# Third mixer of a decoder trunk: mask, scale and maximum in one VectorE operation, half a block of keys left out, another order of work

## The diff under test

- Queries' cosines and rotation matrix take a factor of -1, so the scores come out negated; masks are +1e30 instead of -1e30, the sink is stored negated, and ScalarE's exponential takes `scale=-1.0`.
- One `tensor_tensor_reduce` scales, adds the mask and takes the minimum, starting from the sink, for each of the four rows; the `tensor_reduce` goes. ScalarE waits for each row and not for the whole unit.
- In even units, the first block's scores, exponentials, transposes and products leave out 128 keys (`swa_keys`).
- In even units VectorE copies the second head's transposed weights in place of ScalarE (`second`).
- In the last three slots the early output steps come before the products.
- GpSimd: the fourth unit's multiplication and the sixth unit's sink move into the middle of panel 15's split; the fifth unit's sink moves ahead of that panel.

```diff
-def weights_gpsimd(pool, k, n):
+def weights_gpsimd(pool, k, n, between=None):
...
     for at in range(0, words, PIECE):
+        if between is not None and at >= words // 2:
+            between()
+            between = None
...
+def swa_keys(m, blk):
+    return P if m == 0 and blk == 0 else 0
...
-        if 3 <= v:
-            ev.append(("pv", v - 3, 0))
-        if v >= 0:
-            for _ in range(SWA_FILL[v]):
-                ev.append(("early", fill // 2, fill % 2))
-                fill += 1
+        products = [("pv", v - 3, 0)] if 3 <= v else []
+        steps = [("early", (fill + i) // 2, (fill + i) % 2) for i in range(SWA_FILL[v])] if v >= 0 else []
+        fill += len(steps)
+        ev += steps + products if v >= 16 else products + steps
         if 2 <= v < 18:
-            ev.append(("turn", v - 2, 0))
-        if 2 <= v < 18:
-            ev.append(("high", v - 2, 0))
+            ev += [("turn", v - 2, 0), ("second", v - 2, 0), ("high", v - 2, 0)]
...
         if un:
-            pe.wait_ge(k.s("swa_masked"), 4 * un)
+            pe.wait_ge(k.s("swa_max"), 4 * un)
...
-                key = max(n - 1, 0) * P
-                mm = pe.matmul(k.ps[:, 5 + a, blk * 256:(blk + 1) * 256], b.q[rows, t, n * P:(n + 1) * P],
-                               b.kt[rows, t // 4, key:key + 256], start=True, stop=True)
+                key, count = max(n - 1, 0) * P, 256 - skip
+                mm = pe.matmul(k.ps[:, 5 + a, blk * 256 + skip:(blk + 1) * 256], b.q[rows, t, n * P:(n + 1) * P],
+                               b.kt[rows, t // 4, key:key + count], start=True, stop=True)
...
-                for kh in range(2):
+                for kh in range(swa_keys(un % 2, blk) // P, 2):
                     at = (2 * blk + kh) * P
                     mm = pe.transpose(k.ps[:, (7, 4)[a], at:at + P], s[:, a, blk, kh * P:(kh + 1) * P], k.c("ident"))
...
-            for kh in range(2):
-                chunk = max(n - 1, 0) + kh
+            k0 = swa_keys(m, blk) // P
+            for kh in range(k0, 2):
+                chunk = max(n - 1, 0) + kh - k0
...
-        act.wait_ge(k.s("swa_max"), un + 1)
-        for a in range(2):
-            for blk in range(2):
-                row, n = s[:, a, blk, 0:257], 2 * a + blk
-                act.activation(row, row, ACT.Exp, bias=b.neg[:, m, n:n + 1], accum_out=b.sum[:, m, n:n + 1]
-                               ).then_inc(k.s("swa_exp"), 1)
+        for blk in range(2):
+            for a in range(2):
+                row, n = s[:, a, blk, swa_keys(m, blk):257], 2 * blk + a
+                act.wait_ge(k.s("swa_max"), 4 * un + n + 1)
+                act.activation(row, row, ACT.Exp, bias=b.neg[:, m, n:n + 1], scale=-1.0,
+                               accum_out=b.sum[:, m, n:n + 1]).then_inc(k.s("swa_exp"), 1)
...
-        for a in range(2):
+        for a in range(2 if un % 2 else 1):
             act.wait_ge(k.s(f"swa_turned{a}"), un + 1)
-            act.activation(b.pt[:, un % 2, a, :], k.ps[:, (7, 4)[a], :], ACT.Copy).then_inc(k.s(f"swa_pt{a}"), 1)
+            skip = swa_keys(un % 2, 0)
+            act.activation(b.pt[:, un % 2, a, skip:], k.ps[:, (7, 4)[a], skip:], ACT.Copy).then_inc(k.s(f"swa_pt{a}"), 1)
...
-                dve.scalar_tensor_tensor(s[:, a, blk, 0:256], k.ps[:, 5 + a, blk * 256:(blk + 1) * 256],
-                                         b.fq[:, f:f + 1], b.mask[:, 256 * (m + blk):256 * (m + blk) + 256],
-                                         ALU.mult, ALU.add).then_inc(k.s("swa_masked"), 1)
+                dve.tensor_tensor_reduce(s[:, a, blk, skip:256], k.ps[:, 5 + a, blk * 256 + skip:(blk + 1) * 256],
+                                         b.mask[:, 256 * (m + blk):256 * (m + blk + 1) - skip], b.fq[:, f:f + 1],
+                                         s[:, a, blk, 256:257], ALU.add, ALU.min, b.neg[:, m, n:n + 1]
+                                         ).then_inc(k.s("swa_max"), 1)
         if un:
             inverse(un - 1)
-        dve.wait_ge(k.s("swa_masked"), 4 * un + 4)
-        dve.wait_ge(k.s("swa_sunk"), un + 1)
-        dve.tensor_reduce(b.neg[:, m].rearrange("p (a b) -> p a b", a=2), s[:, :, :, 0:257], AX.X, ALU.max,
-                          negate=True).then_inc(k.s("swa_max"), 1)
+    def second(un, _):
+        if un % 2 == 0:
+            if un >= 2:
+                dve.wait_ge(k.s("swa_pv"), un - 1)
+            dve.wait_ge(k.s("swa_turned1"), un + 1)
+            skip = swa_keys(0, 0)
+            dve.tensor_copy(b.pt[:, 0, 1, skip:], k.ps[:, 4, skip:]).then_inc(k.s("swa_pt1"), 1)
...
+def swa_between(pool, k, panel):
+    def between():
+        swa_weighted(pool, k, 3)
+        swa_sunk(pool, k, 5)
+    return between if panel == 15 else None
...
     elif panel == 14:
         for un in (1, 2):
-            sunk(un + 1)
-            weighted(un)
+            swa_sunk(pool, k, un + 1)
+            swa_weighted(pool, k, un)
+        swa_sunk(pool, k, 4)
     elif panel == 15:
-        for un in range(3, 16):
-            if un < 15:
-                sunk(un + 1)
-            weighted(un)
+        for un in range(4, 16):
+            if 4 < un < 15:
+                swa_sunk(pool, k, un + 1)
+            swa_weighted(pool, k, un)
```

More of the change, by code:

```diff
@@ L2204, in score @@
                 rows = slice(64 * a, 64 * a + 64)
-                n = 2 * m + blk
-                key = max(n - 1, 0) * P
-                mm = pe.matmul(k.ps[:, 5 + a, blk * 256:(blk + 1) * 256], b.q[rows, t, n * P:(n + 1) * P],
-                               b.kt[rows, t // 4, key:key + 256], start=True, stop=True)
+                n, skip = 2 * m + blk, swa_keys(m, blk)
+                key, count = max(n - 1, 0) * P, 256 - skip
+                mm = pe.matmul(k.ps[:, 5 + a, blk * 256 + skip:(blk + 1) * 256], b.q[rows, t, n * P:(n + 1) * P],
+                               b.kt[rows, t // 4, key:key + count], start=True, stop=True)
         mm.then_inc(k.s("swa_scored"), 1)
@@ L2243, in pv @@
                                    b.vt[:, chunk, 64 * head:64 * head + 64], b.pt[:, m, a, at:at + P],
-                                   start=kh == 0, stop=kh == 1)
+                                   start=kh == k0, stop=kh == 1)
         mm.then_inc(k.s("swa_pv"), 1)
@@ L2328, in swa_vector @@
     dve.wait_ge(k.s("mixer_landed"), 64)
-    for cos, perm, g in ((b.cos_k, b.perm_k, k.p("swa_k_norm")), (b.cos_q, b.perm_q, k.p("swa_q_norm"))):
-        dve.tensor_scalar(cos, b.cos, g, None, ALU.mult).then_inc(k.s("swa_setup"), 1)
-        dve.tensor_scalar(perm, b.perm, g, None, ALU.mult).then_inc(k.s("swa_setup"), 1)
+    for cos, perm, g, sign in ((b.cos_k, b.perm_k, k.p("swa_k_norm"), 1.0), (b.cos_q, b.perm_q, k.p("swa_q_norm"), -1.0)):
+        dve.tensor_scalar(cos, b.cos, g, sign, ALU.mult, ALU.mult).then_inc(k.s("swa_setup"), 1)
+        dve.tensor_scalar(perm, b.perm, g, sign, ALU.mult, ALU.mult).then_inc(k.s("swa_setup"), 1)
     norm_vector(dve, k, 4)
@@ L2377, in score @@
         dve.wait_ge(k.s("swa_fq"), t // 4 + 1)
+        dve.wait_ge(k.s("swa_sunk"), un + 1)
         for blk in range(2):
             for a in range(2):
-                f = 8 * t + 2 * (2 * m + blk) + a
-                dve.scalar_tensor_tensor(s[:, a, blk, 0:256], k.ps[:, 5 + a, blk * 256:(blk + 1) * 256],
-                                         b.fq[:, f:f + 1], b.mask[:, 256 * (m + blk):256 * (m + blk) + 256],
-                                         ALU.mult, ALU.add).then_inc(k.s("swa_masked"), 1)
+                f, n, skip = 8 * t + 2 * (2 * m + blk) + a, 2 * blk + a, swa_keys(m, blk)
+                dve.tensor_tensor_reduce(s[:, a, blk, skip:256], k.ps[:, 5 + a, blk * 256 + skip:(blk + 1) * 256],
+                                         b.mask[:, 256 * (m + blk):256 * (m + blk + 1) - skip], b.fq[:, f:f + 1],
+                                         s[:, a, blk, 256:257], ALU.add, ALU.min, b.neg[:, m, n:n + 1]
+                                         ).then_inc(k.s("swa_max"), 1)
         if un:
             inverse(un - 1)
-        dve.wait_ge(k.s("swa_masked"), 4 * un + 4)
-        dve.wait_ge(k.s("swa_sunk"), un + 1)
-        dve.tensor_reduce(b.neg[:, m].rearrange("p (a b) -> p a b", a=2), s[:, :, :, 0:257], AX.X, ALU.max,
-                          negate=True).then_inc(k.s("swa_max"), 1)
+    def second(un, _):
[5 more added lines that the diff above has]
+            dve.tensor_copy(b.pt[:, 0, 1, skip:], k.ps[:, 4, skip:]).then_inc(k.s("swa_pt1"), 1)
     def low(un, _):
@@ L2396, in low @@
                                      ALU.mult, ALU.add).then_inc(k.s("swa_y_split"), 1)
-    do = {"tile": tile_, "normed": normed, "rope": rope, "rope_k": rope, "score": score, "scale": last, "low": low}
+    do = {"tile": tile_, "normed": normed, "rope": rope, "rope_k": rope, "score": score, "scale": last, "low": low,
+          "second": second}
     for what, i, o in swa_events():
@@ L2401, in swa_vector, with swa_sunk @@
             do[what](i, o)
```

(48 more changed lines are left out.)

## What the kernel has to compute

```python
q = _partial_rope(_rmsnorm(q, q_norm), cos, sin)
k = _partial_rope(_rmsnorm(k, k_norm), cos, sin)
...
scores = jnp.einsum('bnqhgd,bnkhd->bnhgqk', qb, kw) * (hd ** -0.5)
...
mask = (diff >= 0) & (diff < WINDOW) & (kpos[:, None, :] >= 0)
scores = jnp.where(mask[None, :, None, None], scores, -jnp.inf)
m = jnp.maximum(jnp.max(scores, axis=-1, keepdims=True), sink)
p = jnp.exp(scores - m)
denom = jnp.sum(p, axis=-1, keepdims=True) + jnp.exp(sink - m)
o = jnp.einsum('bnhgqk,bnkhd->bnqhgd', p / denom, vw).reshape(bsz, s, nq)
return o.astype(h.dtype) @ w_out
```

## The kernel as it stood

| | before |
|---|---|
| device time, median of 3 runs (lowest to highest) | 1797.73 us (1797.21 to 1797.99) |
| the profiled execution's own time, and its span | 1797.72 us, 1795.5 us |
| PE / PEld / DVE / ACT / POOL busy over the span | 98% / 60% / 65% / 63% / 68% |
| granted TensorE clock | 1.00 |
| PE / DVE / ACT / POOL busy, 989 to 1000 us | 9.71 / 7.76 / 10.11 / 9.16 of 11 us |
| 1000 to 1010 us | 8.60 / 9.51 / 8.38 / 5.78 of 10 us |
| 1010 to 1030 us | 20.00 / 17.78 / 18.14 / 11.47 of 20 us |
| 1030 to 1040 us | 8.98 / 9.18 / 9.27 / 5.21 of 10 us |
| 1040 to 1048 us | 6.22 / 0.99 / 4.65 / 2.89 of 8 us |

### Its profile

One profiled execution on the slowest core, in us unless ns is written; L12 is line 12 of the kernel. 1 busy time (PEld: TensorE's weight loads), 2 busy tenths in 40 slices (PEclk: granted clock), 3 DMA queues, 4 the chain that ended last, 5 costly groups with the idle time before them and its releaser, 6 DMA issues.

```text
span 1795.5 us, 25084 instructions
## 1 busy us (share of the span) xinstructions
PE 1754.2 (98%) x8752; PEld 1086.2 (60%) x8752; DVE 1166.7 (65%) x1884; ACT 1130.1 (63%) x1582; POOL 1220.6 (68%) x1776
## 2 busy tenths in 40 slices
PE   7989999999999999999999999999999999999999
PEld 4546666655565556666666666666667766566665
DVE  6886777138988855777237857774267777577720
ACT  8887666456887667666464877665444444866641
POOL 7847777876545467777875658777864444577785
PEclk9999999999999999999999999999999999999999
DMA  7333444444222235444442024444432232244443
GB/s 267 105 95 129 151 143 144 160 149 130 87 90 83 95 94 176 141 151 145 153 138 94 25 71 146 148 146 147 158 118 83 71 95 71 95 158 146 144 157 122
DMA packets 64636, 225.38 MB, mean 126 GB/s; under 512 B 7808, under 2 KB 8192, under 8 KB 64128
## 3 DMA queue, kind: packets, MB, share of 16 engines
q1 hardware_dynamic: 63936, 221.79, 37.5%
q10 hardware_dynamic: 576, 2.01, 0.3%
HBM read 221.57 MB, written 2.10 MB: 125 GB/s over the span
## 4 chain that ended last, share of the span: by engine, by line
PE 75%; DVE 12%; ACT 6%; issue 5%; POOL 1%; DMA 1%; SPq 0%; DVEq 0%; ACTq 0%; POOLq 0%
PE psum L295 22%; PE psum L305 21%; PE psum L337 12%; PE psum L341 12%; PE psum L1807 2%; DVE psum L1593 1%; PE psum L2207 1%; ACT w_big L250 1%; ACT psum L1462 1%; PE psum L2242 1%; DVE arena L1990 1%; DVE psum L1678 1%; DVE arena L1581 1%; DVE arena L1640 1%; DVE arena L1988 1%
## 5 line engine op out<-in xcount | busy, mean ns | idle before, releaser
L266 POOL TENSOR_TENSOR w_rest<-w_panel,w_big 128x256 bf16<-128x256 f32 x1660 | 1169.4, 742 | 526.1 <-ACT w_big L250 526.1
L295 PE MATMUL psum<-x_big,w_big 128*128 128x512 f32 x2248 | 658.1, 426 | 9.3 <-ACT x_big L387 6.9
L305 PE MATMUL psum<-x_rest,w_rest 128*128 128x512 bf16 x2248 | 555.9, 382 | 1.7 <-DVE x_rest L483 1.7
L250 ACT ACTIVATE w_big<-w_panel 128x1024 fp32r<-128x1024 f32 (+1 forms) x415 | 418.2, 1032 | 172.7 <-PE psum L341 99.5
L295 PEld LDWEIGHTS psum<-x_big,w_big 128*128 128x128 f32 x2248 | 418.3, 189 | 132.5 <-issue 25.4
L305 PEld LDWEIGHTS psum<-x_rest,w_rest 128*128 128x128 bf16 x2248 | 188.6, 98 | 283.1 <-issue 102.2
L701 DVE SCALAR_TENSOR_TENSOR psum<-ffn_raw,params,psum 128x512 f32<-128x512 f32 x352 | 264.5, 751 | 7.2 <-ACT psum L655 1.0
L693 DVE TENSOR_TENSOR ffn_raw<-psum,rstd 128x512 f32<-128x512 f32 x176 | 121.3, 691 | 139.0 <-PE psum L305 121.3
L655 ACT ACTIVATE psum<-ffn_raw,params 128x512 f32<-128x512 f32 x176 | 137.4, 782 | 101.7 <-DVE ffn_raw L693 101.3
L337 PE MATMUL psum<-g_big,w_big 128*128 128x512 f32 x704 | 199.3, 423 | 0.0
L547 DVE SCALAR_TENSOR_TENSOR x_resid<-psum,x_resid 128x512 f32<-128x512 f32 x64 | 43.8, 688 | 224.7 <-PE psum L341 216.6
(11 more groups left out here) (263 smaller groups left out, 1814.5 us busy)
## 6 DMA issues: line engine op xcount, KB each, us to landing
w_panel<-in_up SPq DMA_DIRECT2D x176, 512.0 KB, 3.2
w_panel<-in_dn SPq DMA_DIRECT2D x64, 448.0 KB, 3.1
w_panel<-in_ssd_in SPq DMA_DIRECT2D x41, 512.0 KB, 3.6
w_panel<-in_dn SPq DMA_DIRECT2D x32, 512.0 KB, 3.2
w_panel<-in_hgrn_in SPq DMA_DIRECT2D x32, 512.0 KB, 3.6
w_panel<-in_lru_in SPq DMA_DIRECT2D x18, 512.0 KB, 3.3
w_panel<-in_ssd_out SPq DMA_DIRECT2D x16, 512.0 KB, 3.5
w_panel<-in_swa_in SPq DMA_DIRECT2D x12, 512.0 KB, 3.6
```

The costliest lines, as they stand in the source:

```text
L250: act.activation(k.w1[:, slot, 0:words], k.w[:, slot, 0:words], ACT.Copy, scale=(SHIFT - 1) / SHIFT).then_inc(k.s("panel_big"), 1)
L266: rest = pool.tensor_tensor(k.w2[:, slot, a], k.w[:, slot, a], k.w1[:, slot, a].bitcast(F32), ALU.subtract)
L295: pe.matmul(out, k.w1[:, slot, q * m:(q + 1) * m], k.x1[:, q, :], start=q == 0, stop=False)
L305: mm = pe.matmul(out, k.w2[:, slot, q * m:(q + 1) * m], k.x2[:, q, :], start=False, stop=q == DT - 1)
```

## Expected

PE was taken to set the pace in the third mixer's attention, the softmax chain at both ends. Keys left out, 5 us, plus the ends, 2.5 us, made 7.5 us: 1790.2 us, range 1786.5 to 1795.5.

## On the chip

About level: a run takes 0.3% more time than it did.

The changed kernel takes 1802.68 us (median of 9 runs), against 1797.8 us for the kernel before (9 runs beside it): a ratio of 1.003, 95% interval 1.0021 to 1.0038. It is slower by 4.9 us; a time of 1790.2 us was forecast. The profiled execution took 1802.11 us, its span is 1800.2 us. A single execution can take 4 to 6 us more than all others of its kernel (here one of the nine, 1807.73 us), so medians are compared.

The account below looks back on a forecast made before the run.

Parts of the forecast that it names:

- In the middle this is hidden behind PE.: Third mixer's attention, middle units: dropping the separate maximum, 1.2 us per unit on DVE, gains nothing behind PE's work.
- The new GpSimd order takes that wait away.: Where PE doesn't hide the softmax chain: DVE's 1.50 us wait for GpSimd's sink copy goes; PE then waited 1.32 us.
- The keys left out, 5 us.: Eight even units: fewer score columns, products and transposes save PE 0.75 us each, 6.0 us in all, taken as 5.
- The two ends, 2.5 us.: Both ends of the attention stage: sink-copy wait gone, drain's PE idle of some 2 us gives back 1; together 2.5 us.
- The copies on VectorE cost nothing.: Even units: weights copied by DVE fit into time the dropped maximum leaves free, costing nothing on the path.
- The way to slower: the fused operation at 0.78 us each, 1803 us.: Ten middle units: four fused operations, 3.1 us, plus 1.06 us score loop at 4.3 against 3.62 us; slower overall 0.09.

## Afterwards

### Why the prediction was wrong

It forecast 1790.2 us, faster by 7.5; the change made the kernel slower, 1802.68 us against 1797.8.

**The main cause is one wait in a new place.** The fused operation takes the sink as its starting value, so VectorE waits for GpSimd's sink copy ahead of its four operations per unit. Before, it waited for it behind them, ahead of the maximum alone. (The excerpt of the diff shows the line of this wait where it goes and not where it stands now.) On GpSimd's queue that copy stands behind the multiplication of the unit two earlier; that multiplication waits for VectorE's inverse, and the inverse stands in VectorE's queue behind the four operations of the unit in between. So the four operations of one unit, the inverse, the multiplication and the sink copy lie in a ring that is gone through once per unit. Its links in the trace: 1.94 or 1.68 us for the four operations (odd and even units), 0.18 for the inverse with its hand-over, 1.62 or 1.84 for the multiplication, 0.2 for the copy and 0.17 back to VectorE. That is 8.20 us for two units, where TensorE had needed 7.24. Neither engine was full: of the 20 us from 1010 to 1030 VectorE was busy 12.05 and GpSimd 9.29, and VectorE stood idle for 24.6 us in all in front of these operations. With that wait taken off VectorE (a table of sinks as the starting value, ScalarE waiting for the copy) and all else left as changed, the kernel took 1790.77 us, 11.9 us less; with that wait alone moved in the kernel before, it took 1806.52 us, 8.5 us more than without. Some 2.9 of these 8.5 us go with TensorE at half its clock; in the changed kernel the clock also fell, but off the chain.

The hand-overs of the ring are in no instruction's duration: the chain has 0.03 to 0.09 us of "issue" or queue time at each. The Trainium skill says so in "Perfetto Trace Analysis", section "Per-instruction lifecycle: what the profiler-reported window actually captures": a slice leaves out the wait for semaphores and their propagation. The trace agrees, with 0.25 us of such pieces per unit between VectorE and GpSimd.

Point by point:

- *"In the middle this is hidden behind PE."* Said of the shorter softmax chain: between the ends TensorE would go on setting the pace, at 3.62 us a unit. This step failed. It took the limit from the trace before and put what the new operation has to wait for at nothing; the ring over VectorE and GpSimd took 4.10 us a unit. The price: from the seventh unit's scores to the sixteenth's it took 36.65 us after 32.23.
- *"The new GpSimd order takes that wait away."* Said of the 1.50 us that VectorE waited for a sink copy at the start of the stage. It failed for the same reason. That wait ahead of the maximum is gone, but with the wait now ahead of the four operations it waited 2.68 us for a copy behind an earlier panel's split, and TensorE 2.71 us for VectorE. From the third unit to the seventh it took 17.42 us instead of 14.97. With the wait off VectorE it took 12.52, and 13.47 with all keys put back as well: the 1.5 us forecast for this end were there to gain.
- *The keys left out, 5 us.* Right as a mechanism, a little large: 4.1 us by the two kernels without the sink's wait, 1794.84 us with all keys and 1790.77 us without. The middle shows 0.53 us for an even unit (7.24 us for two units, then 6.71) where 0.75 was added up; 8 times 0.53 is 4.2. In the changed kernel TensorE did not set the pace, so less work on it could not shorten the middle. Only the ring got shorter by the missing keys: by an estimate from its links (1.68 for 1.94 us and 1.62 for 1.84), 0.5 us in two units.
- *The two ends, 2.5 us.* A little small: with the wait off VectorE and all keys put back the kernel took 1794.84 us, 3.2 us less than before, and its trace has the gain at the two ends, 1.50 us at the start and 2.40 in the drain, where 1.5 and 1 were counted. Even in the changed kernel the drain was 2.2 us shorter. Whether the shorter softmax chain or the new order of the output steps gave it was not tried.
- *The copies on VectorE cost nothing.* Nothing contradicts it: TensorE stays on the chain throughout the middle when they are there and the loop is not.
- *The way to slower: the fused operation at 0.78 us each, 1803 us.* The time is nearly the measured one, by luck. From one fused operation to the next it is 0.47 us, and the same operations ran in the kernel that took 1790.77 us. Its own terms, 3.1 and 1.06 us, also add up to 4.2 us a unit and not 4.3, which gives some 1801 us.

So the sum itself, 7.5 us, came nearly true in the kernel that has the change without that wait (7.2 us gained), in part by luck: the keys were put 0.9 us too high and the drain 1.4 too low. What was missing was a look at each wait that the change moves. The moved line could be read in the new kernel, and the order of GpSimd's queue beside it.

### What to carry to other kernels

When an operation is fused, it waits for all that its parts waited for, and from the beginning. Take each wait that moves up and follow it back through the queues, in their order, until it ends at work long done or comes round to the engine that waits; if it comes round, add up the ring with its hand-overs and compare it with the engine that sets the pace. A ring shows in a profile as two engines that alternate on the chain, both well below full, while the former limit waits; a value that is constant (here the sinks) should come from a table and not through another engine's queue.

### What the runs showed of the hardware

- Fusing the reduction into the elementwise operation costs VectorE little: 128x256 from PSUM run from start to start in 0.47 us with the minimum, 0.40 us without (1.66 us for four to the end of the last), and the separate maximum had cost 1.22 us for the same four rows. The accumulator's read, 0.08 us, shows as an instruction of its own.
- In the changed kernel, after 2.7 us without work and just as TensorE came back, its granted clock fell to 0.50, 1.2 GHz, for some 3 us, in a stage where otherwise 1.00 was granted; a score step took 1.99 us instead of 1.13. In the kernel before with the moved wait, the same came with 3.51 us without work and lay on the chain: scores, products and transposes took 5.87 us together, where they take 2.95 at the full clock. In these two kernels the fall cost time only where TensorE was on the chain. The Trainium skill has the two levels in "TensorE: Matmul & The Clock Gate", Part 1, with idleness as what brings the lower one; the rows agree.
